# Latent-attention weighing: three rounded products against one plain-float product

### Which function is being tuned?

```python
def block(args):
    qn_b, qp_b = args
    s = (jnp.einsum('bqhd,bkhd->bhqk', qn_b, k_nope)
         + jnp.einsum('bqhr,bkr->bhqk', qp_b, k_pe))
    p = jax.nn.softmax(s.astype(jnp.float32) * scale, axis=-1).astype(v.dtype)
    return jnp.einsum('bhqk,bkhd->bqhd', p, v)
```

### Which lines change?

The value tile and the tile of turned probabilities are kept in plain float, without the rests; `m_weigh` makes one float32 product per 128 keys where it made three in fp32r. The rests of probabilities and values, and with them two subtractions on VectorE and the semaphore `s_copied_b`, are gone; TensorE waits for ScalarE's copy (`s_copied_a`) and VectorE's meta rows (`s_meta`) instead. The probabilities have a slot for each half of the head. The meta rows keep their rounded parts. Both tiles take as many bytes as the pairs did.

```diff
-                mv_high = sb("mv_high", [P, 2, 4, P], F32R, a)
-                mv_low = sb("mv_low", [P, 2, 4, P], F32R, a)
+                mv = sb("mv", [P, 2, 4, P], F32, a)
...
-                mp_high = sb("mp_high", [P, 4, 2 * P], F32R, a)
-                mp_low = sb("mp_low", [P, 4, 2 * P], F32R, a)
+                mp = sb("mp", [P, 2, 4, 2 * P], F32, a)
...
             def m_turn(i, c, t):
                 pe.wait_ge(s["s_probs"], i * 16 + (8 * c + 2 * t + 1))
                 if c or t:
-                    pe.wait_ge(s["s_copied_b"], i * 8 + (4 * c + t))
+                    pe.wait_ge(s["s_copied_a"], i * 8 + (4 * c + t))
+                    pe.wait_ge(s["s_meta"], i * 16 + (8 * c + 2 * t))
...
-                pe.wait_ge(s["s_copied_b"], i * 8 + (4 * c + 2 * p + 2))
+                pe.wait_ge(s["s_copied_a"], i * 8 + (4 * c + 2 * p + 2))
+                pe.wait_ge(s["s_meta"], i * 16 + (8 * c + 4 * p + 4))
...
                 for a in range(4):
-                    pe.matmul(acc, mv_high[:, z_, a, :], mp_high[:, a, :], start=a == 0, stop=False)
-                    pe.matmul(acc, mv_high[:, z_, a, :], mp_low[:, a, :], start=False, stop=False)
-                    pe.matmul(acc, mv_low[:, z_, a, :], mp_high[:, a, :], start=False, stop=False)
+                    pe.matmul(acc, mv[:, z_, a, :], mp[:, p, a, :], start=a == 0, stop=False)
...
-                act.activation(mp_high[:, :, t % 2 * P:(t % 2 + 1) * P],
+                act.activation(mp[:, t // 2, :, t % 2 * P:(t % 2 + 1) * P],
...
-                act.activation(mv_high[:, c % 2, :, :], ps[:, 2, :].rearrange("p (a d) -> p a d", d=P), ACT.Copy)
+                act.activation(mv[:, c % 2, :, :], ps[:, 2, :].rearrange("p (a d) -> p a d", d=P), ACT.Copy)
...
-                dve.wait_ge(s["s_copied_a"], i * 8 + (4 * c + t + 1))
-                dve.tensor_tensor(mp_low[:, :, q], ps[:, 4, :].rearrange("p (a q) -> p a q", q=P),
-                                  mp_high[:, :, q].bitcast(F32), ALU.subtract).then_inc(s["s_copied_b"], 1)
...
-                dve.tensor_tensor(mv_low[:, c % 2, :, :], ps[:, 2, :].rearrange("p (a d) -> p a d", d=P),
-                                  mv_high[:, c % 2, :, :].bitcast(F32), ALU.subtract)
```

More of the change, by code:

```diff
@@ L445, in program @@
             mv_cleared mv_kept mv_turned mv_high_ mv_low_ mg_part mg_done
-            s_scored s_top s_exp s_inv s_probs s_turned s_meta s_copied_a s_copied_b s_summed s_y s_high s_low
+            s_scored s_top s_exp s_inv s_probs s_turned s_meta s_copied_a s_summed s_y s_high s_low
             om_added rel_in nb_ready
```

### What did one profiled run look like?

The page is one execution under the profiler, slowest core; times in us unless marked ns, Lnnn a source line. Parts: engine busy times, 40 slices in busy tenths (PEclk is TensorE's granted clock), DMA queues, the critical chain, the costliest instruction groups (busy, mean ns, idle before and its releaser), DMA issues.

```text
span 1297.1 us, 20092 instructions
## 1 busy us (share of the span) xinstructions
PE 1272.1 (98%) x6790; PEld 1040.6 (80%) x6790; DVE 729.9 (56%) x1393; ACT 471.1 (36%) x1027; POOL 623.4 (48%) x416
## 2 busy tenths in 40 slices
PE   7999999999999999999999999999999999999998
PEld 6877777778788888888887878888888788888877
DVE  5226867566774545452223788778734466565631
ACT  3232333412422222221112456666502545555531
POOL 5523323247454434435654144444437777777722
PEclk9999999999999999999999999999999999999999
DMA  6423222133233332333334211111133232222113
GB/s 179 107 48 98 66 80 65 55 95 95 81 114 97 88 106 81 101 90 89 93 98 114 65 50 50 49 32 49 50 91 98 76 96 78 77 77 77 65 34 98
DMA packets 190611, 105.42 MB, mean 81 GB/s; under 512 B 19174, under 2 KB 186444, under 8 KB 190556
## 3 DMA queue, kind: packets, MB, share of 16 engines
q1 hardware_dynamic: 190108, 104.00, 28.1%
q0 software_dynamic: 432, 0.69, 0.3%
q10 hardware_dynamic: 16, 0.00, 0.0%
HBM read 102.57 MB, written 2.10 MB: 81 GB/s over the span
## 4 chain that ended last, share of the span: by engine, by line
PE 88%; DVE 5%; POOL 2%; issue 2%; ACT 2%; DMA 1%; DVEq 0%; SPq 0%; ACTq 0%; POOLq 0%
PE ps L390 20%; PE ps L391 19%; PE ps L392 19%; PE ps L421 7%; PE ps L1482 1%; PE ps L1400 1%; PE ps L1484 1%; PE ps L1483 1%; POOL w_low L369 1%; PE ps L1431 1%; PE ps L1160 1%; PE ps L1411 1%; PE ps L403 1%; PE ps L404 1%; PE ps L407 1%
## 5 line engine op out<-in xcount | busy, mean ns | idle before, releaser
L369 POOL TENSOR_TENSOR w_low<-w_raw,w_high 128x1024 fp32r<-128x1024 f32 x180 | 439.7, 2445 | 478.8 <-DVE w_high L364 473.6
L390 PE MATMUL ps<-h_high,w_high 128*128 128x512 f32 x816 | 332.5, 407 | 0.5 <-DVE h_low L530 0.4
L391 PE MATMUL ps<-h_low,w_high 128*128 128x512 f32 x816 | 323.4, 396 | 0.0
L392 PE MATMUL ps<-h_high,w_low 128*128 128x512 f32 x816 | 322.2, 395 | 0.0
L364 DVE CAST w_high<-w_raw 128x1024 fp32r<-128x1024 f32 x183 | 151.3, 828 | 123.9 <-DMA w_raw<-in_w_in_dram 45.6
L390 PEld LDWEIGHTS ps<-h_high,w_high 128*128 128x128 f32 x816 | 154.0, 189 | 40.2 <-issue 5.4
L392 PEld LDWEIGHTS ps<-h_high,w_low 128*128 128x128 f32 x816 | 154.1, 189 | 35.3
L391 PEld LDWEIGHTS ps<-h_low,w_high 128*128 128x128 f32 x816 | 154.0, 189 | 33.9 <-issue 2.6
L1712 ACT ACTIVATE z<-ps,cv 128x512 f32<-128x512 f32 x42 | 32.7, 778 | 147.3 <-PE ps L392 147.3
L2314 DVE SCALAR_TENSOR_TENSOR z<-ps,cv,z 128x511 f32<-128x511 f32 x42 | 31.4, 749 | 91.8 <-ACT z L1712 91.8
L391 PE MATMUL ps<-m_low,w_high 128*128 128x512 f32 x176 | 69.4, 395 | 0.0
(11 more groups left out here) (378 smaller groups left out, 2457.7 us busy)
## 6 DMA issues: line engine op xcount, KB each, us to landing
w_raw<-in_w_in_dram SPq DMA_DIRECT2D x150, 256.0 KB, 3.2
w_raw<-in_w_up_dram SPq DMA_DIRECT2D x88, 256.0 KB, 3.2
w_raw<-in_w_out_dram SPq DMA_DIRECT2D x44, 256.0 KB, 3.0
w_raw<-in_w_down_dram SPq DMA_DIRECT2D x32, 256.0 KB, 3.0
w_raw<-in_w_down_dram SPq DMA_DIRECT2D x16, 192.0 KB, 2.6
rel<-in_rel_bias_dram SPq DMA_DIRECT2D x16, 192.0 KB, 3.0
x_tok<-in_x_dram SPq DMA_DIRECT2D x4, 512.0 KB, 5.5
w_raw<-in_w_ob_dram SPq DMA_DIRECT2D x8, 256.0 KB, 2.8
```

Source lines behind the costliest of these rows:

```text
L369: pool.tensor_tensor(w_low[:, n % RING, :], w_raw[:, n % RAW, :], w_high[:, n % RING, :].bitcast(F32), ALU.subtract).then_inc(low_made, 1)
L390: pe.matmul(acc, wh, mh, start=first and k == 0, stop=False)
L391: pe.matmul(acc, wh, ml, start=False, stop=False)
L392: done = pe.matmul(acc, wl, mh, start=False, stop=last and k == tiles - 1)
```

### How fast was the old version?

| | before |
|---|---|
| median of 3 runs | 1298.43 us (1297.32 to 1300.28) |
| profiled execution | 1298.83 us, its span 1297.1 us |
| PE busy | 1272.1 us (98%) |
| PEld (weight loads) busy | 1040.6 us (80%) |
| DVE busy | 729.9 us (56%) |
| ACT busy | 471.1 us (36%) |
| POOL busy | 623.4 us (48%) |
| PE, share of the chain that ended last | 88% |
| granted TensorE clock, mean | 0.995 |
| from 850 to 880 us of the span (latent heads) | PE 29.86, DVE 23.00, ACT 19.70 us busy of 30 |

### What did the forecast say?

The prediction took TensorE to bound the kernel, most of all in the latent heads. It summed 1298.4 + 5.0 (multiplications) - 2.2 (ended waits) = 1301.2 us, between 1299.0 and 1303.8, with 0.53 for slower by over 0.2%.

### What happened to the run time?

The kernel needs nearly the same time, 0.28% more.

| | before | after |
|---|---|---|
| median | 1298.19 us (20 runs) | 1301.42 us (20 runs) |
| ratio, 95% interval | | 1.0028 (1.0020 to 1.0035) |
| span of the profiled execution | 1297.1 us | 1301.1 us |
| PE busy, records | 1272.1 us, 6790 | 1275.8 us, 6726 |
| DVE busy, records | 729.9 us, 1393 | 722.7 us, 1353 |

The changed kernel is 3.2 us slower by the medians. VectorE has its 40 subtractions less and TensorE 64 records less, and the time still rises. One of the 20 runs before took 1387.8 us, far above the others (1295.3 to 1301.0), and is not counted in the ratio.

What follows compares the result with a forecast made beforehand.

Steps and rivals of the forecast that it cites:

- The multiplications: In each weighing, four plain-float products (1.73 us) replace twelve rounded ones (1.41 us): 0.31 us more, 16 times, +5.0 us on TensorE.
- the relief of VectorE: Subtractions removed from VectorE count only where TensorE waited: 2.0 us at the weighings and 0.2 us at transposes, 2.2 us back.
- the longest of four waits of the weighing: Latent heads: this 1.5 us wait gives back 0.7 us, as the meta rows' small subtraction still ends just before.
- the three others: Latent heads: the remaining three waits of the weighing, under 0.6 us on average, should vanish, giving 1.3 us back.
- 0.2 us at the transposes: Latent heads: 0.2 us of the waits of the transposes on VectorE was to be given back.
- The rival way to no slowdown: VectorE, relieved of 27 us, frees scores, softmax and transposes: about 4.5 us back, end 1298.9 us; within 0.2% had 0.43.

### Why was the prediction nearly right in time, and where its steps failed?

**The multiplications are the main cause, and they cost what was worked out.** The prediction read from sums in plain float elsewhere in the program that such a product makes two records of about 0.216 us for 256 columns, against 0.118 us for a rounded one, so that four of them (1.73 us) are slower than twelve rounded ones (1.41 us). The weighing went from 1.53 to 1.84 us, 0.31 us more, sixteen times: 5.0 us. With the changed kernel's multiplications alone turned back to twelve rounded ones, the ratio to the kernel before fell from 1.0028 (1.0020 to 1.0035) to 1.0001 (0.9992 to 1.0011). The Trainium skill says on its page "FP8 and Floating Point Precision", TensorE Precision Notes, that true FP32 takes four passes through the array. The trace agrees nearly: 0.43 us for a plain-float product of 256 columns is 3.7 times 0.118 us, though it is shown as two records.

**The waits did not vanish.** The prediction took 2.2 us back from the relief of VectorE: 0.7 us at the longest of four waits of the weighing, 1.3 us because the three others (under 0.6 us each) were to go with the subtraction they waited for, and 0.2 us at the transposes. The longest wait shrank as forecast: 1.07 us of TensorE became 0.27, 0.8 us given back for 0.7. The step on the three others failed. They became longer by 0.3 us each (from 0.4 to 0.7 us between the products around the weighing), because the weighing then waits for the small meta rows, and these queue on VectorE behind the scaling of the next head's queries, which took 1.87 us where it had taken 0.86: GpSimd's subtraction no longer came behind it. With the meta rows alone put ahead of that scaling, the waits were gone and the ratio was 1.0004 (0.9996 to 1.0013) instead of 1.0028. The 0.2 us at the transposes failed too: the weight loads there waited 0.7 us for VectorE before and after.

On who waits, the Trainium skill's page "SBUF — State Buffer", Who interferes with whom, says that a VectorE instruction with two SBUF inputs contends with a GpSimd instruction that reads SBUF, that the ports the two share are an exclusive lock, and that the order of issue decides who blocks. The trace agrees: with VectorE first the scaling and the subtraction took 0.86 and 1.78 us, otherwise 1.87 and 1.33 us, and wherever the scaling met an operation of GpSimd that was under way or began with it, it ended 0.55 us after that one (twenty meetings in five traces). That it is the port and nothing else was not tried.

**What came back came from elsewhere.** Two gains stand where the prediction had none. The longer weighing hides a wait: VectorE's copy of the next queries, for which TensorE stood after three weighings, is done while the weighing still runs (0.31 us each, three times; kept when the multiplications alone are changed, absent when they alone are turned back). And the subtraction of the values, for which the prediction took nothing back, had held the bank that the next head's keys and values are written to: 0.26 us each, three times, under the name "issue" in the list of waits. Over the latent heads that makes 5.0 - 0.8 - 3 x (0.31 + 0.26) + 3 x 0.31 = 3.4 us, as in the trace (from the first scores after the long wait to the last weighing 198.2 us for 194.8). The forecast was +2.8 us (5.0 - 2.2); the medians show +3.2. That the total came so near is in part luck: the terms from which the prediction took 2.2 us back gave nothing together (0.8 us less at one wait, 0.9 us more at three), and two gains that it did not have gave 1.7 us.

**The relief of VectorE is worth what its neighbours make of it.** The forecast of the relief's 2.2 us was wrong as a size of its own: taken alone, with rounded multiplications kept, it gave nothing (1296.90 us, where the kernel before took 1296.75 on the same chip). Beside the longer weighings it gave some 3 us: with the plain-float products but VectorE's subtractions kept, the kernel took 1304.37 us, a ratio of 1.0052 (1.0039 to 1.0065). There the subtraction of 0.69 us still came after the stretched scaling, and each of three weighings waited 1.15 us. The rival way to no slowdown, that VectorE relieved of 27 us frees the whole chain, did not come about: the waits of the weighing hung on the order of one queue, not on the sum of VectorE's work.

### What carries over to other kernels?

Where TensorE sets the time, count the records a product becomes and how long each holds the engine before trading three rounded products for one in plain float: here eight records of 0.216 us replaced twelve of 0.118 us. Work taken from another engine pays only by the waits it ends, and these have to be found one by one, the unnamed ones too; after the change the next item in that engine's queue takes the place of what was removed. Before removing work to end a wait, see whether moving the waited-for item ahead in its queue ends it: one exchange of two calls was worth as much here (a ratio of 1.0028 became 1.0004) as leaving out the 40 subtractions (1.0052 became 1.0028).

### What was not expected of the hardware?

**The order of two starts decides 1 us.** The same scaling lasts 0.74 us at its shortest and 1.87 us at its longest, the same GpSimd subtraction 1.31 to 1.89 us. In each of the five traces four scalings meet an operation of GpSimd that is under way or starts within 0.01 us of it; alone the scaling takes 0.74 us, and all twenty of these end 0.545 to 0.556 us after GpSimd's operation. In the eight cases in which the subtraction came while the scaling ran, it ended 1.19 to 1.21 us after the scaling. So the times come out as if the two took turns.

In the kernel before, the scaling waited out the end of the weight subtraction that GpSimd had in hand (814.73 + 2.84 = 817.57) and then went ahead of the next one. In the changed kernel the operation in hand began 0.42 us earlier (814.31 for 814.73) and ended as the scaling began, the next subtraction started in the same hundredth of a microsecond, and the scaling waited for all of it. The order turned so in three of the four pairs of heads; in the first, GpSimd was ahead before the change too.

VectorE's work becomes long beside GpSimd's a second time outside the change, in the first pair of the neighbourhood heads. The waits of PE there, of the kernel before:

```profile
PE ps L1400 <- POOL nq_low L779: 2.7, 1, 2.7
```

and of the kernel after:

```profile
PE ps L1409 <- DVE ne L2612: 3.3, 1, 3.3
```

VectorE's division there, of the kernel before and of the kernel after (one fence for each; GpSimd's three subtractions ran from 1032.68 to 1037.59 and from 1035.78 to 1040.86):

```profile
1031.78 0.57 DVE L2619 TENSOR_SCALAR ne<-ne,nm 128x208 f32<-128x208 f32 x2
```

```profile
1035.55 5.44 DVE L2612 TENSOR_SCALAR ne<-ne,nm 128x208 f32<-128x208 f32 x2
```

These 0.6 us are what the profiled spans (4.0 us apart) have over the 3.4 us of the latent heads; from 1065 us on the two traces keep their distance to 0.01 us. Whether each execution of the changed kernel pays them isn't shown: two of the other three kernels have the wait of 2.7 us again. That the order of two starts is the cause here too was not tried.

**TensorE's clock falls after a stop, but not after each.** In the kernel after, TensorE stood 1.8 us before the second scores of the first head, ran on, and then its granted clock fell (from 760 to 762 us it was 0.50, the lower of its two levels, 1.2 GHz for 2.4; windows: busy us of PE, PEld, DVE, ACT and POOL, granted clock, DMA share, GB/s):

```profile
756.00:760.00 4.00, 2.19 (x16) 1.97 (x15) 3.10 (x6) 1.78 (x4) 3.33 (x2) 0.93 0.49 131
760.00:764.00 4.00, 4.00 (x13) 2.78 (x12) 2.85 (x9) 2.77 (x6) 0.64 (x2) 0.65 0.49 131
```

With the meta rows ahead it stood as long at the same place, and the clock stayed at its upper level:

```profile
756.00:760.00 4.00, 3.84 (x22) 3.00 (x22) 3.55 (x9) 2.85 (x6) 2.12 (x2) 1.00 0.67 199
760.00:764.00 4.00, 4.00 (x26) 3.56 (x25) 2.07 (x5) 2.46 (x5) 2.96 (x2) 1.00 0.03 7
```

The kernel before has the dip too (0.90 and 0.67 in the same windows), so it isn't part of the difference. It is worth 1.2 us here (from the last product of these scores to the first of the next 6.20 us, with the meta rows ahead 4.97), over a third of what the whole change costs. Single profiles are therefore better compared over two heads in the steady part. Why one stop is followed by a dip and the other not stays open.
